# Softmax denominators: elementwise accumulation on VectorE and GpSimd in place of a ones-matmul per key block

## The edit

The exponentials of a tile are summed block by block, in f32: every third block by GpSimd into ACC[0], the others by VectorE into ACC[1]. At the end of a tile VectorE adds the two, splits the sum into a bf16 part and a bf16 remainder (HL), and TensorE sums both over the 128 partitions by two ones-matmuls into lb. ACC and HL have no second buffer for the next tile.

```diff
--- before.py
+++ after.py
@@ -581,6 +581,8 @@
             BST = [RS[:, 16384 + i * 4096: 16384 + (i + 1) * 4096] for i in range(2)]
             MA = RS[:, 24576:32768].rearrange("p (q a b) -> p q a b", q=2, a=8)
             RC = [rsf(32768 + i * 1024, 512) for i in range(2)]
+            ACC = [RW[:, 30720 + i * 1024: 30720 + (i + 1) * 1024].bitcast(F32) for i in range(2)]
+            HL = [RS[:, 34816 + i * 512: 34816 + (i + 1) * 512] for i in range(2)]
             for i in range(2):
                 S.add("vector", lambda e, i=i: e.memset(AL[i][0:8, :], 0.0), writes=["AL%d" % i])
                 S.add("vector", lambda e, i=i: e.memset(AL[i][0:3, :], -1.0), reads=["AL%d" % i], writes=["AL%d" % i])
@@ -602,12 +604,13 @@
                     n = len(kbs)
                     pending = []
 
-                    def emit_pv(idx, kb, pt_i, first, last, ob=ob, lb=lb):
+                    def emit_pv(idx, kb, pt_i, first, last, ob=ob):
                         def pv(e):
-                            e.matmul(PB[ob][:, :], lhsT=VV[i][:, kb, :], rhs=PT[pt_i], start=first, stop=last)
-                            return e.matmul(PB[lb][:, :], lhsT=ones_bf[:, :], rhs=PT[pt_i], start=first, stop=last)
-                        S.add("tensor", pv, reads=["PT%d" % pt_i] + keys + ["ones"], writes=["pb%d" % ob, "pb%d" % lb])
-
+                            return e.matmul(PB[ob][:, :], lhsT=VV[i][:, kb, :], rhs=PT[pt_i], start=first, stop=last)
+                        S.add("tensor", pv, reads=["PT%d" % pt_i] + keys, writes=["pb%d" % ob])
+
+                    seenP = [False]
+                    seenD = [False]
                     for idx, kb in enumerate(kbs):
                         sbk = idx % 4
 
@@ -620,6 +623,20 @@
                         pt_i = idx % 4
                         S.add("scalar", lambda e, sbk=sbk, pt_i=pt_i: e.activation(out=PT[pt_i], in_=PB[sbk][:, :], func=AF.Exp),
                               reads=["pb%d" % sbk], writes=["PT%d" % pt_i])
+                        if idx % 3 == 0:
+                            if not seenP[0]:
+                                seenP[0] = True
+                                S.add("gpsimd", lambda e, pt_i=pt_i: e.tensor_copy(out=ACC[0], in_=PT[pt_i]), reads=["PT%d" % pt_i], writes=["accP"])
+                            else:
+                                S.add("gpsimd", lambda e, pt_i=pt_i: e.tensor_tensor(out=ACC[0], in0=ACC[0], in1=PT[pt_i], op=ALU.add),
+                                      reads=["PT%d" % pt_i, "accP"], writes=["accP"])
+                        else:
+                            if not seenD[0]:
+                                seenD[0] = True
+                                S.add("vector", lambda e, pt_i=pt_i: e.tensor_copy(out=ACC[1], in_=PT[pt_i]), reads=["PT%d" % pt_i], writes=["accD"])
+                            else:
+                                S.add("vector", lambda e, pt_i=pt_i: e.tensor_tensor(out=ACC[1], in0=ACC[1], in1=PT[pt_i], op=ALU.add),
+                                      reads=["PT%d" % pt_i, "accD"], writes=["accD"])
                         pending.append((idx, kb, pt_i))
                         if len(pending) > 2:
                             a = pending.pop(0)
@@ -627,6 +644,15 @@
                     while pending:
                         a = pending.pop(0)
                         emit_pv(a[0], a[1], a[2], a[0] == 0, a[0] == n - 1)
+                    S.add("vector", lambda e: e.tensor_tensor(out=ACC[1], in0=ACC[1], in1=ACC[0], op=ALU.add), reads=["accP", "accD"], writes=["accD"])
+                    S.add("vector", lambda e: e.tensor_copy(out=HL[0], in_=ACC[1]), reads=["accD"], writes=["HLhi"])
+                    S.add("vector", lambda e: e.tensor_tensor(out=ACC[1], in0=ACC[1], in1=HL[0], op=ALU.subtract), reads=["accD", "HLhi"], writes=["accD"])
+                    S.add("vector", lambda e: e.tensor_copy(out=HL[1], in_=ACC[1]), reads=["accD"], writes=["HLlo"])
+
+                    def lmm(e, lb=lb):
+                        e.matmul(PB[lb][:, :], lhsT=ones_bf[:, :], rhs=HL[0], start=True, stop=False)
+                        return e.matmul(PB[lb][:, :], lhsT=ones_bf[:, :], rhs=HL[1], start=False, stop=True)
+                    S.add("tensor", lmm, reads=["HLhi", "HLlo", "ones"], writes=["pb%d" % lb])
                     rc = RC[qt % 2]
                     S.add("vector", lambda e, rc=rc, lb=lb: e.reciprocal(out=rc, in_=PB[lb][:, :]), reads=["pb%d" % lb], writes=["RC%d" % (qt % 2)])
                     dst = oT[:, kt_out, qt * 512:(qt + 1) * 512]
```

## The program it belongs to

```python
# mixer A: each chunk of 64 frames attends to itself and the 8 chunks before it
logits = einsum('bcqhd,bckhd->bhcqk', q, k_band) * scale + bias   # invalid keys: -1e30
o_a = einsum('bhcqk,bckhd->bcqhd', softmax(logits), v_band)
# mixer B: causal over all 4096 keys, with cumulated forget gates
logits = einsum('bqhd,bkhd->bhqk', q_i, k) * scale + c_i[..., :, None] - cum_k[:, :, None, :]
o_b = einsum('bhqk,bkhd->bqhd', softmax(where(causal, logits, -1e30)), v)
```

## Baseline

| | |
|---|---|
| time, two executions | 10521.14 and 11158.62 us |
| profiled execution: its own time, its span | 10519.68 us, 10518.1 us |
| busy share: TensorE, VectorE, ScalarE, GpSimd | 93%, 10%, 13%, 7% |
| granted TensorE clock, mean of the cores | 0.962 to 0.965 |
| ones-matmul (L608) | 1216 times, busy 464.6 us |
| exponential (L621) | 1216 times, 598 ns each |
| multiply by the reciprocal (L633) | 64 times, 692 ns each |
| an f32 add of 512 columns on GpSimd (L715, another stage) | 1266 ns each |
| bias load, from issue to landing, median | 9.3 us |

### Its profile

The page is one execution under the profiler, slowest core; times in us unless marked ns, Lnnn a source line. Parts: engine busy times, 40 slices in busy tenths (PEclk is TensorE's granted clock), DMA queues, the critical chain, the costliest instruction groups (busy, mean ns, idle before and its releaser), DMA issues.

```text
span 10518.1 us, 106934 instructions; the slowest of 8 cores (10469.6 to 10518.1 us)
## 1 busy us (share of the span) xinstructions
PE 9769.6 (93%) x44544; PEld 4286.9 (41%) x44544; DVE 1089.7 (10%) x1002; ACT 1393.7 (13%) x2240; POOL 694.8 (7%) x778
## 2 busy tenths in 40 slices
PE   5989897899999999699999979799999999999995
PEld 3444443444444444232222434344444444444442
DVE  1010100100000000551111110200000000000001
ACT  2010200200000001255553001100000000000000
POOL 0000000000000000000000210000000000000000
PEclk8999898999999999899999989899999999999997
DMA  9696969965555545541112667654455445498878
GB/s 171 109 173 111 172 91 152 166 105 95 89 98 99 97 89 99 109 92 37 37 37 42 137 141 152 155 89 85 79 91 89 85 81 88 85 197 178 183 164 233
DMA packets 991674, 1205.25 MB, mean 115 GB/s; under 512 B 122528, under 2 KB 841408, under 8 KB 978288
## 3 DMA queue, kind: packets, MB, share of 16 engines
q0 software_dynamic: 712192, 726.36, 45.6%
q1 hardware_dynamic: 279008, 472.06, 14.4%
HBM read 1771.41 MB, written 153.22 MB: 183 GB/s over the span
## 4 chain that ended last, share of the span: by engine, by line
PE 88%; DMA 6%; DVE 3%; issue 1%; SPq 1%; another core or an unknown queue 1%; ACT 0%; POOL 0%; DVEq 0%; ACTq 0%; POOLq 0%
PE pb L398 51%; PE pb L411 15%; PE pb L832 10%; PE pb L607 3%; PE pb L676 3%; PE pb L615 2%; DMA RW<-w_in 2%; PE pb L608 2%; DVE RS L341 1%; DMA RW<-hid_d 1%; PE pb L351 1%; DMA RS<-xw 1%; SPq L86 1%; DMA out<-RS 1%
## 5 line engine op out<-in xcount | busy, mean ns | idle before, releaser
L398 PE MATMUL pb<-RA,RW 128*128 128x512 bf16 x24832 | 5379.4, 380 | 94.3 <-DMA RW<-w_in 34.0
L398 PEld LDWEIGHTS pb<-RA,RW 128*128 128x128 bf16 x24832 | 2433.5, 98 | 3039.1 <-issue 121.8
L411 PE MATMUL pb<-RW,RA 128*128 128x512 bf16 x7680 | 1691.9, 383 | 116.9 <-DMA RW<-w_out 65.4
L411 PEld LDWEIGHTS pb<-RW,RA 128*128 128x128 bf16 x7680 | 757.8, 99 | 1042.4 <-issue 160.7
L621 ACT ACTIVATE RW<-pb 128x512 bf16<-128x512 f32 x1216 | 721.2, 598 | 705.1 <-PE pb L676 393.9
L832 PE MATMUL pb<-RW 128*128 128x512 bf16 x2624 | 570.3, 380 | 11.2 <-DMA RW<-hid_d 11.1
L86 POOL DMA_DIRECT2D RW<-w_in x352 | 308.5, 892 | 3917.2 <-PE pb L398 2457.4
L615 PE MATMUL pb<-RW 128*128 128x512 bf16 x1216 | 469.6, 386 | 95.9 <-DMA RA<-sp_d 60.1
L607 PE MATMUL pb<-RW 128*128 128x512 bf16 x1216 | 472.2, 388 | 10.9 <-DVE RA L633 9.3
L442 DVE CAST RS<-pb 128x512 bf16<-128x512 f32 x176 | 121.6, 692 | 3449.6 <-PE pb L411 2179.9
L832 PE MATMUL pb<-RW,RA 128*128 128x512 bf16 x2048 | 445.1, 380 | 25.3 <-DMA RW<-w_d 25.3
(11 more groups left out here) (75 smaller groups left out, 2416.9 us busy)
## 6 DMA issues: line engine op xcount, KB each, us to landing
RW<-w_in POOLq DMA_DIRECT2D x352, 1024.0 KB, 22.4
RW<-w_g POOLq DMA_DIRECT2D x84, 1024.0 KB, 16.4
RW<-w_u POOLq DMA_DIRECT2D x84, 1024.0 KB, 17.6
RW<-w_d POOLq DMA_DIRECT2D x80, 1024.0 KB, 13.9
RW<-hid_d SPq DMA_DIRECT2D x40, 2048.0 KB
RS<-xw SPq DMA_DIRECT2D x32, 2048.0 KB
RW<-w_out POOLq DMA_DIRECT2D x32, 1024.0 KB, 21.8
x_d<-RS SPq DMA_DIRECT2D x128, 256.0 KB
```

Of the source, the lines that this page charges most:

```text
L398: ins = e.matmul(PB[banks[hf]][:, :], lhsT=tv[:, kt % 8, cbi * 128:(cbi + 1) * 128], rhs=actT[:, kt, tok0 + hf * 512: tok0 + (hf + 1) * 51 ...
L411: ins = e.matmul(PB[bk][:, :], lhsT=actT[:, kt, tb * 128:(tb + 1) * 128], rhs=tv[:, kt % 8, :], start=(kt == 0), stop=(kt == nk - 1))
```

## Measured

Change in run time: +8.2%.

The changed kernel takes 11359 us where the one before takes 10517 us (the lowest times of each). The ratio of the times, over all the executions compared, is 1.082, with a 95% interval of 1.077 to 1.087: 8% slower.

The account below looks back on a forecast made before the run. TensorE was taken to bound the forgetting stage, VectorE much of the chunked stage. A loss of 180 us less a gain of 100 put it 80 us above 10520 us; forecast 10600 us, range 10490 to 10770.

Parts of the forecast that it names:

- The ones-matmul is worth 0.21 us a block, 206 us in mixer B: Forgetting stage (mixer B): removing the ones-matmul from 960 blocks saves 0.21 us of TensorE issue each, 206 us, all on the path.
- A stop of 2.6 us at each tile's end, 83 us, and some 20 us more at half clock: Forgetting stage: TensorE waits 2.6 us for closing operations in each of 32 tiles, 83 us, plus some 20 us at half clock.
- The adds fit beside TensorE in mixer B: Forgetting stage: in 2.6 us, the time of three blocks, VectorE needs 1.2 us and GpSimd 1.27, so the adds fit.
- forecast gain of 100 us: Forgetting stage: about 100 us gained, the 206 us saved less the tile-end stops and the half-clock time.
- Mixer A loses 180 us to VectorE: Chunked stage (mixer A): accumulations, closing operations and waiting make it about 475 us against 295, 180 us slower.
- The strongest way to be slower: Both stages: adds take 0.9 us, stops halve TensorE's clock for first blocks, about 10760 us; slower by over 2% had 0.16.
- The sum of 80 us slower: Whole kernel: 180 us lost in the chunked stage less 100 us gained in the forgetting stage, against 10520 us.

## Looking back

### Why the prediction was wrong

The main cause of the slowdown is TensorE's clock in mixer B (the forgetting attention, 960 key blocks). The change makes TensorE stop for 3.3 us on average at each tile's end (101 us in 31 recorded stops), and takes the ones-matmul out of each block, so that a block is left with two full matmuls and one of 8 rows. The stop takes the clock down from 2.4 to 1.2 GHz, and with this mix it hardly comes back: mixer B ran at a granted clock of 0.51 and took 1628 us instead of 1061, 567 of the 851 us lost. With the ones-matmul mostly left out and no stop the clock stayed at 1.00 and mixer B took 874 us, so the thin blocks alone do no harm. With the stop and the ones-matmul kept, the clock was 0.79 and mixer B took 1444 us: the stop alone already cost 383 us, and on top of it the thin blocks, worth 187 us by themselves, cost a further 184. With the stop, the thin blocks and few of the adds it took 1623 us at 0.51. With the closing steps moved into the next tile, waits of up to 2.9 us remained and sufficed: 1424 us at 0.57. With the change whole, but the forget matmul on 128 rows, the clock was 0.93, mixer B took 1030 us and the kernel 10781 us instead of 11359. Even then the change didn't pay: mixer B gained 31 us and mixer A lost 272.

Point by point:

- *The ones-matmul is worth 0.21 us a block, 206 us in mixer B* (960 times 0.215). Right at full clock: with it mostly left out and nothing in its place, mixer B gained 187 us for the 832 of 960 blocks that lost theirs. In the changed kernel, at 1.2 GHz, a block took 1.50 us instead of 1.07, so that the gain became a loss.
- *A stop of 2.6 us at each tile's end, 83 us, and some 20 us more at half clock.* This is the step that failed. The stops took 3.3 us each and 101 us in all, near enough: in the one looked at, the four closing operations took 2.7 us as forecast, and the rest was a wait for GpSimd's last add. But the time at half clock afterwards was priced per stop, after mixer A, where every matmul has 128 rows and the clock returned soon (in the changed kernel, 4.5 us after one stop). In mixer B it lasted through the tiles. At 0.85 us a block, with the masks and the stops, TensorE would have needed about 944 us (816 for 960 blocks, 27 for 128 masks of 0.215 us, 101 for the stops); VectorE's adds would perhaps have held the stage at the 1030 us that it took with the 128-row matmul. The clock's share of the 1628 us is thus 600 to 680 us, an estimate from those rows, where 20 were put down.
- *The adds fit beside TensorE in mixer B.* They did so in the changed kernel because TensorE was slow: its adds took 0.69 us there, and cutting most of them left the stage at 1623 us. Where the clock was held by the 128-row matmul, VectorE was busy 874 of 1030 us and set the pace, since its adds took 1.10 us on average and not 0.6. So the forecast gain of 100 us was probably too high at full clock as well: with the 128-row matmul it was 31 us.
- *Mixer A loses 180 us to VectorE.* The mechanism was right, the size too small: it lost 271 us. The adds were sized at 0.6 us and the casts at 0.35; they took 0.97 and 0.43 to 0.55, so that adds and closing operations came to 6.7 us a tile (124 us for the adds, 17.5 for the first casts and 72 for the closing operations, over 32 tiles) instead of 4.7. That is 64 of the missing 91 us. Adds for only half of the blocks brought the stage from 569 to 495 us. Moving the closing steps past the stop gave back 55 us and did not rescue mixer A: VectorE was then busy 93% of the time in two stretches of 100 us.
- *The strongest way to be slower: VectorE and GpSimd slow each other, and each stop halves the clock for the tile's first blocks, 10760 us.* Both named mechanisms exist. The second decided: the clock was halved not for a tile's first blocks but for nearly all of them. The first acted in mixer A of the changed kernel (adds of 0.97 us), but not in its mixer B (0.69). It showed there once the clock was held by the 128-row matmul: an add that met one of GpSimd took 1.55 us instead of 0.69, and with most of GpSimd's adds away mixer B fell from 1030 to 865 us.

The sum of 80 us slower thus had a direction that held and a size ten times too small. The direction owes something to luck: it came from mixer A's loss outweighing a gain of 100 us in mixer B, and mixer B lost 567.

Two things stay open. How much of mixer A's 271 us is the lower clock and how much VectorE's load was not measured apart, but the clock's part looks small: with the ones-matmul kept the clock there was 0.75 instead of 0.69, and the stage took 564 us instead of 569. And it isn't shown what it is about the blocks with an 8-row matmul that keeps the clock down, the few rows or the wider spacing of the starts that comes with them.

### What to carry to other kernels

Taking matmuls out of a loop pays their issue time only if TensorE's clock survives it: look at the granted clock of the stage, and at whether the same change adds a stop. Here the thinner blocks alone gained 187 us in mixer B, the stop alone cost 383, and both together cost 567. A small matmul on few rows can be the weak member of such a loop; running it on 128 rows with zero weights took 0.58 ms off the changed kernel at no issue cost (three matmuls 0.21 to 0.22 us apart, where the 8-row one has starts 0.31 us apart on both sides of it). And splitting elementwise f32 work between VectorE and GpSimd doesn't add up their rates: price VectorE's adds with GpSimd running beside them.

### What the runs showed of the hardware

- The same three matmuls a block ran at either level of the clock and kept it: at 1.00 through 874 us where nothing interrupted them for longer than 0.7 us, and at 0.50 for 500 us, with TensorE busy 499 of them, after a wait of 2.42 us had taken the clock down. The Trainium skill, page "TensorE: Matmul & The Clock Gate", section "What's actually happening", says that the throttled state is the default and that activity releases it. The stops agree with that (at the one shown the clock went from 1.00 to 0.50). That a TensorE busy without a recorded gap stays at the lower level is not in its description, and here the measurement decides.
- For the clock it mattered on how many rows the third matmul of a block ran: with 8 rows 0.51, with 128 rows, 120 of them with zero weights, 0.93. The starts of the matmuls also moved closer (0.31 us to 0.21 to 0.22 at full clock), and which of the two counts is not shown.
- VectorE's f32 add of two SBUF operands and GpSimd's add ran almost entirely one behind the other: 1.55 us instead of 0.69 for the add that started 0.15 us after GpSimd's of 1.15 us. The Trainium skill, page "SBUF — State Buffer", section "SBUF: two separate sides", calls the pair of ports that the two share an exclusive lock held for the whole instruction, also for a VectorE operation with two SBUF inputs against a GpSimd operation that reads SBUF, as both adds here do. The trace agrees but for about 0.15 us: counted from the start of GpSimd's add, VectorE's ended after 1.70 us, which is GpSimd's 1.15 us and 0.55 of VectorE's own 0.69.
